# Sums moved between engines in a diffusion block on eight cores: squares folded by VectorE before one ones-matmul, and both spectrum sums on VectorE

## The chip, the cores and the metric

The kernel runs on all 8 cores of one Trainium2 chip. Each core computes 128 of the 1024 latent tokens and repeats the work that all tokens need. The metric is the device time of the slowest core, in microseconds, as the median of the runs. The engines are called TensorE (PE in the rows), VectorE (DVE), ScalarE (ACT), GpSimd (POOL) and SyncE (SP, which only issues transfers); SPq and ACTq are queues from which transfers are issued.

## What is computed

One layer of a diffusion block, in float32, on `x` (1024 tokens of 1024 channels) and `ctx` (256 context tokens):

```
hx = modulate(rmsnorm(x, g1), sh1, sc1)        # sh, sc, g: six vectors of silu(c) @ w_mod + b_mod
hc = modulate(rmsnorm(ctx, g1), csh1, csc1)
px = hx @ w_in                                 # columns of four mixers and four gates
A  : bg * dwconv3(cg * xin)                    # short gated conv
B  : softmax over a 2-D window of hx and all of hc, 8 heads
C  : x0 * (fft_conv(u, filter) + u * skip),  u = x1 * v after dwconv3
D  : silu(layernorm(dwconv31(a * sigmoid(g))))
x  = x + g1 * ((sum of gate_i * branch_i @ w_i) @ w_o)
x  = x + g2 * swiglu(modulate(rmsnorm(x, g2n), sh2, sc2))
```

Two pieces matter here. The rmsnorms of the context tokens and of a core's own tokens with their halo need a sum of squares over 1024 channels for 414 tokens. Those tokens lie in the free dimension and the channels on partitions, as 8 tiles of 128, so the sum over a tile's partitions is a matmul with a matrix of ones. Branch C multiplies the spectrum of `u`, block by block of 128 tokens, with the filter's spectrum `kspec` (cosine and sine parts) and sums the eight products.

## The kernel before

The order of the work on every engine is written out by hand, with semaphores between engines. Weights come as 107 chunks of 1 MB, listed in `CHUNKS`; SyncE issues them in that order, each waiting until the memory it will fill is free (`chunk_load`), so one load that must wait holds up all behind it. The stages:

1. Start. The token tiles `xr` and eight chunks of the modulation weights (`mod_w`) are loaded. ScalarE squares, VectorE sums. `mod_rows` (L601) and `mod_columns` (L617) on TensorE turn `silu(c) @ w_mod` into columns; `mod_take` (L1357) on VectorE reads these; then ScalarE makes `h_hi` and VectorE `h_lo` (L1388), two float parts of the normalised tokens. ScalarE issues three small loads, `dl`, `skip_row` and `w4`, after its eight squares.
2. Eight half steps `s` = 0 to 7 on TensorE over all 1024 tokens (matmuls of L681 to L683, three per tile and half). `conv3(s)` on VectorE takes each result; GpSimd splits the weights of the next ones (`split`, L552 to L555). Behind `s` = 1 stands `token_sums` (L649): eight float32 matmuls with ones over the eight tiles of squares `sq2`, for the 414 other tokens. VectorE waits for them behind `conv3(1)`, takes the root's argument (L1297), refines, and scales the context tokens (L1399); GpSimd then applies `aff` and `mod` to them in eight instructions (L564), ahead of its `split` for `s` = 4. From `s` = 2 the filter's blocks are transformed between (`lag_block`, L656, L665, L666), and from `s` = 4 the own tokens' chunks (`own_chunk`, L693).
3. Keys and values, then keys turned and queries made. The normalised queries lie in `qraw`.
4. The own-token stage, eight rounds `i` = 0 to 7 on TensorE: `own_chunk(NB + i)` (L693), `q_turn` in round 3, `u_turn`, `u_dft` (L825, L826), `gate_strips` (L601), and every second round `gate_row_sum` (L841). VectorE per round: `own_out` (L1492 to L1499), every second round `gate_row` (L1632), and `combine` (L1620 to L1625), which multiplies the spectrum with `kspec` into `pa` and `pb` and adds `pa` to `acca`. GpSimd adds `pb` to `accb` (L571). At the end VectorE makes the last two sums (L1642, L1644), for which the inverse transform waits.
5. Attention's scores (L875) and the sixteen gate chunks (L773), branches, output projection and the feed-forward part.

The chunk `("own", 8)`, used in round 4, goes to the 8 KB per partition from offset 20 KB. `qraw` and `qsq` lie there too, so its load waits for `s_qtr`, the turn of the queries in round 3.

Of the kernel before, what the change touches and what calls it, by code (L numbers as in the profile page):

```python
# [24 lines left out]
ALU = mybir.AluOpType  # L25
# [138 lines left out]
def layer_program(nc, w, xc, xown, vec, mats, deltas, skip, filt, w4, bias, gbias, out):  # L164
    with ExitStack() as ctx:
# [3 lines left out]
        def sem(name):  # L169
            return ctx.enter_context(nc.semaphore(name))  # L170
# [67 lines left out]
        kraw = [at(f"kraw{t}", kb, [P, DB]) for t, kb in enumerate((185, 187, 189, 191, 195, 197, 162))]  # L238
        v_tok = at("v_tok", 116, [P, KEYT, DB])
        kT = at("kT", 0, [P, NB, KEYS])  # L240
        qraw = at("qraw", 20, [P, DB])
        qsq = at("qsq", 22, [P, DB])
        qT = at("qT", 156, [P, NB, P])
        ksq = at("ksq", 158, [P, DB])
        kr = at("kr", 156, [P, 3, KEYT * HEADS])
# [86 lines left out]
        s_cs = sem("s_cs")  # L332
        s_sq = sem("s_sq")
        s_sq2 = sem("s_sq2")
        s_ss = sem("s_ss")
        s_sum = sem("s_sum")
        s_nv = sem("s_nv")
# [43 lines left out]
        s_utok = sem("s_utok")  # L381
        s_ud = sem("s_ud")
        s_prod = sem("s_prod")
        s_pim = sem("s_pim")
        s_hy = sem("s_hy")
        s_inv = sem("s_inv")
        s_zhy = sem("s_zhy")
# [88 lines left out]
        @block.sync  # L476
        def _(sp):
            def chunk_load(n):
                if CHUNKS[n][0] == "mod":
                    j = CHUNKS[n][1]  # L480
                    sp.dma_start(mod_w[j][:, :], w[n]).then_inc(s_raw[SLOTS + j], 16)
                    return
                if BEFORE[n] is not None:
                    sp.wait_ge(*freed(BEFORE[n]))
                elif CHUNKS[n] == ("u", 1):

                    sp.wait_ge(s_used, 7)
                elif CHUNKS[n] == ("late", 0):

                    sp.wait_ge(s_used, 8)  # L490
                elif CHUNKS[n] == ("own", 4):

                    sp.wait_ge(s_vmm, KEYT)
                elif CHUNKS[n] == ("own", 6):

                    sp.wait_ge(s_ktr, NB)
                elif CHUNKS[n] == ("own", 8):

                    sp.wait_ge(s_qtr, 1)
                elif CHUNKS[n] == ("gate", 4):  # L500

                    sp.wait_ge(s_prod, NBLK)
                elif CHUNKS[n] == ("gate", 3):

                    sp.wait_ge(s_utr, NBLK)
                elif CHUNKS[n] == ("gate", 6):

                    sp.wait_ge(s_pim, NBLK - 1)
                elif CHUNKS[n] == ("branch", 3):

                    sp.wait_ge(s_inv, 1)
                elif CHUNKS[n] == ("branch", 4):

                    sp.wait_ge(s_as, PAIRS)
                elif CHUNKS[n] == ("wo", 0):

                    sp.wait_ge(s_av, PAIRS)
                    sp.wait_ge(s_zhy, 1)
                elif CHUNKS[n] == ("wo", 2):

                    sp.wait_ge(s_used, rank(WHERE["gate", 15], read_by_pe))
                    sp.wait_ge(s_zcf, NB)
                elif CHUNKS[n] == ("fi", 4):

                    sp.wait_ge(s_yev, 8)
                sp.dma_start(raw[SLOT[n]][:, :], w[n]).then_inc(s_raw[SLOT[n]], 16)

            sp.dma_start(f_sb[:, :], filt).then_inc(s_filt, 16)
            for k in range(KT):
                sp.dma_start(xr[:, k, 0:T], xc[k][:, 0:T]).then_inc(s_x[k], 16)  # L530
            for n in range(len(CHUNKS)):
                chunk_load(n)
                if CHUNKS[n] == ("u", 1):
                    tokens = xc.rearrange("k p t -> p k t")
                    sp.dma_start(xr[:, :, T:TC], tokens[:, :, T:TC]).then_inc(s_xc, 16)
                    sp.dma_start(ho[:, :, :], tokens[:, :, TC:NT]).then_inc(s_xo, 16)
            for h in range(2):
                t = slice(h * HALF, (h + 1) * HALF)
                sp.wait_ge(s_yo, h + 1)
                sp.dma_start(out[:, t], x1n[:, t]).then_inc(s_out, 16)  # L540
            sp.wait_ge(s_out, 32)

        @block.gpsimd
        def _(pool):
            nc.gpsimd.memset(zero[:, :], 0.0).then_inc(s_gate0, 1)
            pool.wait_ge(s_gate0, 1)

            def split(s):
                place = arrived(pool, *([("u", s // 2), ("kv", (s - 8) // 2)][s >= 8]))
                part = place[:, s % 2 * 1024:(s % 2 + 1) * 1024]  # L550
                pool.wait_ge(*parts_read(s - 2))
                nc.gpsimd.tensor_tensor(zero[:, 1:2], zero[:, 0:1], zero[:, 0:1], ALU.add)  # L552
                nc.gpsimd.tensor_scalar(whi[:, s % 2, :], part, 1.0, 0.0, ALU.mult, ALU.add).then_inc(s_hi, 1)
                pool.wait_ge(s_hi, s + 1)
                nc.gpsimd.tensor_tensor(wlo[:, s % 2, :], part, whi[:, s % 2, :].bitcast(F32),  # L555
                                        ALU.subtract).then_inc(s_split, 1)


            pool.wait_ge(s_split, 2)
            for s in range(2, 4):  # L560
                split(s)
            pool.wait_ge(s_cy, 1)
            for k in range(KT):
                nc.gpsimd.tensor_scalar(xr[:, k, T:TC], xr[:, k, T:TC], aff[:, k, 1:2], mod[:, k, 1:2], ALU.mult,  # L564
                                        ALU.add).then_inc(s_ct, 1)
            for s in range(4, 16):
                split(s)

            for j in range(1, NBLK):
                pool.wait_ge(s_prod, j + 1)  # L570
                nc.gpsimd.tensor_tensor(accb[:, :, :], accb[:, :, :], pb[:, j % 2, :, :], ALU.add).then_inc(s_pim, 1)  # L571
                pool.wait_ge(s_pim, j)

        @block.tensor
        def _(pe):
# [68 lines left out]

            def token_sums():

                pe.wait_ge(s_sq2, 1)
                for k in range(KT):
                    mm = mmul(bank(7)[:, 0:NT - T], ones, sq2[:, k, :], start=k == 0, stop=k == KT - 1)  # L649
                mm.then_inc(s_sum, 1)  # L650


            def taps(b):
# [43 lines left out]
            for s in range(2 * NB):  # L697
# [3 lines left out]
                for k in range(KT):  # L701
                    if s == 0:
                        if k in (1, 2):
                            mod_rows(5 + k)
                        if k == 3:
                            mod_columns(3)
                        pe.wait_ge(s_hlo, k + 1)
                    if s == 1 and k == 0:
                        pe.wait_ge(s_mod, 3)
                    if k == 4 and s >= 5:  # L710
                        lag_block(2 * s - 7)
                    for half in range(2):
                        t = slice(half * HALF, (half + 1) * HALF)
                        c = slice(k * P, (k + 1) * P)
                        mm = mm3(bank(2 * (s % 2) + half), whi[:, s % 2, c], wlo[:, s % 2, c],
                                 h_hi[:, k, t], h_lo[:, k, t], k == 0, k == KT - 1)
                mm.then_inc(s_up, 1)
                if s == 2:
                    pe.wait_ge(s_const, 48)
                    pe.wait_ge(s_fh, 1)  # L720
                if s >= 2:
                    lag_block(s - 2 if s < 5 else 2 * s - 6)
                if s == 1:
                    token_sums()
                if s >= 4:
                    if s == 4:
                        pe.wait_ge(s_ho, 1)
# [316 lines left out]
        def _(act):  # L1044
# [30 lines left out]
            for k in range(KT):  # L1075
# [3 lines left out]
                func(sq[:, k % 2, :], xr[:, k, 0:T], ACT.Square).then_inc(s_sq, 1)  # L1079
                if k == 2:  # L1080
                    sin(0)
            for o, i in ((dl[:, :], deltas), (skip_row[:, :], skip), (w4_sb[:, :], w4)):
                act.dma_start(o, i).then_inc(s_const, 16)
            act.wait_ge(s_nv, 1)
            rsqrt(rstd[:, :], bank(4, width=T), D).then_inc(s_r0, 1)

# [11 lines left out]
            for k in range(KT):  # L1098
                if k == 4:
                    piece_hi(1)  # L1100
                    row_out(3)
                    act.wait_ge(s_mod, 3)
                act.wait_ge(s_xn, k + 1)
                func(h_hi[:, k, 0:T], xr[:, k, 0:T], ACT.Identity, bias=mod[:, k, 0:1]).then_inc(s_hh, 1)
# [173 lines left out]
        def _(dve):  # L1278
# [239 lines left out]
            for s in range(2 * NB):  # L1518
# [6 lines left out]
                conv3(s)  # L1525
                if s == 0:
                    filter_direction()
                if s == 1:
                    dve.wait_ge(s_sum, 2)
                    mean_eps(nv2[:, :], bank(7)[:, 0:NT - T], D).then_inc(s_nv, 1)  # L1530
                    dve.wait_ge(s_nv, 2)
                    token_scale()
# [80 lines left out]
            def combine(j):  # L1613

                dve.wait_ge(s_ud, j + 1)
                spectrum = bank(4 + 2 * (j % 2), 2).rearrange("p (r c) -> p r c", r=2)
                if j >= 3:
                    dve.wait_ge(s_pim, j - 2)
                dst = pb[:, j % 2, :, :] if j else accb
                own.mark(tt((pa if j else acca)[:, :, :], spectrum, kspec[:, j, :, :], ALU.mult))  # L1620
                tt(dst[:, 0, :], spectrum[:, 0, :], kspec[:, j, 1, :], ALU.mult)
                tt(dst[:, 1, :], spectrum[:, 1, :], kspec[:, j, 0, :], ALU.mult).then_inc(s_prod, 1)  # L1622
                own.wait()
                if j:
                    own.done(tt(acca[:, :, :], acca[:, :, :], pa[:, :, :], ALU.add))  # L1625

            def gate_row(g):
# [12 lines left out]
            combine(NBLK - 1)  # L1640
            gate_row(3)
            own.mark(tt(acca[:, 0, :], acca[:, 0, :], acca[:, 1, :], ALU.subtract))  # L1642
            dve.wait_ge(s_pim, NBLK - 1)
            tt(accb[:, 0, :], accb[:, 0, :], accb[:, 1, :], ALU.add).then_inc(s_hy, 1)  # L1644


# [328 lines left out]
```

## Time and profile before

| | before |
|---|---|
| median of 3 runs | 605.61 us (605.06 to 612.92) |
| profiled execution | 601.92 us |
| span of its slowest core (core 5) | 600.1 us |
| spans of the eight cores | 590.4 to 600.1 us |
| TensorE matmul busy | 548.2 us, 91% |
| VectorE busy | 430.6 us, 72% |
| ScalarE busy | 225.3 us, 38% |
| GpSimd busy | 81.4 us, 14% |
| mean granted TensorE clock, core 5 | 0.924 |
| GpSimd's seven sums, L571 | 22.4 us, 3205 ns each |
| ones-matmuls of the 414 tokens, L649 | 6.6 us |

The profile is that of core 5. Busy time of an engine that is not on the chain of work that ended last costs nothing. The granted clock is given as a share of TensorE's upper level of 2.4 GHz: 0.50 is its lower level, 1.2 GHz.

### The profile page before, as it was taken

To read this page: it belongs to the slowest core of one execution; us is meant where nothing else is said; L and a number is where in the kernel's file an instruction comes from. 1 tells how busy PE (TensorE), PEld (TensorE's weight loads), DVE (VectorE), ACT (ScalarE), POOL (GpSimd) and SP (SyncE) were. 2 spreads that over 40 slices of the span, in tenths; PEclk is the share of its full clock that TensorE was granted. 3 is DMA by queue.
4 is the path that set the end of the run, shared out by engine and by line. 5 is a ranking of instruction groups with operands and counts; after the bars stand their busy time and mean duration, and the time that the engine had idled before them with its cause. 6 is when DMAs were issued, how large, how long until landed. Compare 5 with 4: busy or idle time off the path is not lost.

```text
span 600.1 us, 6397 instructions; the slowest of 8 cores (590.4 to 600.1 us)
## 1 busy us (share of the span) xinstructions
PE 548.2 (91%) x2452; PEld 395.3 (66%) x2452; DVE 430.6 (72%) x637; ACT 225.3 (38%) x249; POOL 81.4 (14%) x62
## 2 busy tenths in 40 slices
PE   1467999999999999998998999999999869999996
PEld 0124778786787788886766655455558657888885
DVE  4888985785453799988363679783638879787884
ACT  2524520142332003003211123345766575666561
POOL 0000325204022053420003432000000000000000
PEclk9986989998899899999998999989898968888899
DMA  8994820032610603128887997976879997999800
GB/s 232 331 342 171 258 71 0 1 105 106 210 31 40 211 0 141 72 85 271 278 276 209 341 329 257 328 280 209 283 248 312 347 359 260 320 335 330 297 0 35
DMA packets 21120, 124.74 MB, mean 208 GB/s; under 512 B 2145, under 2 KB 4321, under 8 KB 7266
## 3 DMA queue, kind: packets, MB, share of 16 engines
q1 hardware_dynamic: 19072, 119.05, 59.6%
q10 hardware_dynamic: 2018, 5.29, 3.0%
q8 instruction: 19, 0.31, 0.2%
q14 instruction: 11, 0.09, 0.1%
HBM read 123.80 MB, written 0.52 MB: 207 GB/s over the span
## 4 chain that ended last, share of the span: by engine, by line
PE 83%; DMA 6%; DVE 5%; ACT 2%; SPq 2%; issue 1%; DVEq 0%; ACTq 0%
PE ps L681 17%; PE ps L683 16%; PE ps L682 16%; PE ps L773 11%; PE ps L693 8%; DMA mod_w<-in_w 5%; PE ps L579 2%; PE ps L601 2%; DVE raw_lo L1655 2%; PE ps L656 1%; PE ps L666 1%; PE ps L665 1%; PE ps L875 1%; PE ps L894 1%; DMA raw<-in_w 1%
## 5 line engine op out<-in xcount | busy, mean ns | idle before, releaser
L1655 DVE TENSOR_TENSOR raw_lo<-raw,raw_hi 128x2048 fp32r<-128x2048 f32 x45 | 101.6, 2288 | 19.4 <-ACT raw_hi L1046 19.2
L1046 ACT ACTIVATE raw_hi<-raw 128x2048 fp32r<-128x2048 f32 x45 | 84.9, 1909 | 20.7 <-PE ps L683 11.9
L773 PE MATMUL ps<-raw,ho 128*128 128x512 f32 x144 | 67.9, 626 | 0.0
L681 PE MATMUL ps<-h_hi,whi 128*128 128x512 f32 x128 | 55.5, 434 | 4.6 <-DVE h_lo L1388 4.6
L693 PEld LDWEIGHTS ps<-ho,raw 128*128 128x128 f32 x384 | 48.5, 196 | 8.4 <-issue 4.9
L683 PE MATMUL ps<-h_hi,wlo 128*128 128x512 f32 x128 | 52.2, 408 | 0.0
L682 PE MATMUL ps<-h_lo,whi 128*128 128x512 f32 x128 | 52.1, 407 | 0.0
L693 PE MATMUL ps<-ho,raw 128*128 128x130 f32 (+1 forms) x384 | 50.0, 290 | 1.9 <-DMA raw<-in_w 1.9
L773 PEld LDWEIGHTS ps<-raw,ho 128*128 128x128 f32 x144 | 27.9, 199 | 33.5 <-issue 33.5
L681 PE MATMUL ps<-whi,h_hi 128*128 128x512 f32 x112 | 45.2, 404 | 0.0
L683 PE MATMUL ps<-whi,h_lo 128*128 128x512 f32 x112 | 44.4, 397 | 0.0
L682 PE MATMUL ps<-wlo,h_hi 128*128 128x512 f32 x112 | 44.4, 397 | 0.0
L681 PE MATMUL ps<-raw_hi,h_hi 128*128 128x512 f32 x88 | 38.3, 435 | 0.9 <-DVE h_lo L1770 0.9
L682 PE MATMUL ps<-raw_lo,h_hi 128*128 128x512 f32 x88 | 37.1, 421 | 0.0
L683 PE MATMUL ps<-raw_hi,h_lo 128*128 128x512 f32 x88 | 37.1, 421 | 0.0
L1046 ACT ACT_TABLE_LOAD x28 | 35.9, 1283 | 2.8 <-PEq L1968 1.7
L555 POOL TENSOR_TENSOR wlo<-raw,whi 128x1024 fp32r<-128x1024 f32 x14 | 35.8, 2554 | 1.2
L1513 DVE SCALAR_TENSOR_TENSOR cfo<-cfm,v_sb,cfo 128x128 f32<-128x128 f32 x120 | 34.3, 360 | 0.0
L681 PEld LDWEIGHTS ps<-h_hi,whi 128*128 128x128 f32 x128 | 25.5, 199 | 13.3 <-issue 5.5
L571 POOL TENSOR_TENSOR accb<-accb,pb 128x1024 f32<-128x1024 f32 x7 | 22.4, 3205 | 78.8 <-DVE pb L1622 78.8
L1426 DVE SCALAR_TENSOR_TENSOR tap_t<-tapwin,ps 128x512 f32<-128x512 f32 x9 | 6.2, 688 | 36.8 <-PE ps L656 36.7
L1046 ACT ACTIVATE kspec<-ps 128x1024 f32<-128x1024 f32 x9 | 9.2, 1026 | 61.3 <-PE ps L666 61.3
(250 smaller groups left out, 976.7 us busy)
## 6 DMA issues: line engine op xcount, KB each, us to landing
raw<-in_w SPq DMA_DIRECT2D x99, 1024.0 KB, 8.5
mod_w<-in_w SPq DMA_DIRECT2D x8, 1024.0 KB, 28.2
xr<-in_xc SPq DMA_DIRECT2D x8, 512.0 KB, 13.0
a_b<-in_bias ACTq DMA_DIRECT2D x8, 320.0 KB, 7.5
xr<-in_xc SPq DMA_DIRECT2D x1, 1024.0 KB, 12.4
modr<-in_gbias ACTq DMA_DIRECT2D x1, 1024.0 KB, 13.3
ho<-in_xc SPq DMA_DIRECT2D x1, 632.0 KB, 14.3
xo_t<-in_xown ACTq DMA_DIRECT2D x1, 512.0 KB, 10.9
```

The source lines that it names most:

```text
L555: nc.gpsimd.tensor_tensor(wlo[:, s % 2, :], part, whi[:, s % 2, :].bitcast(F32), ALU.subtract).then_inc(s_split, 1)
L571: nc.gpsimd.tensor_tensor(accb[:, :, :], accb[:, :, :], pb[:, j % 2, :, :], ALU.add).then_inc(s_pim, 1)
L579: return nc.tensor.transpose(o, x, ident)
L601: mm = mmul(o[s, :], csp[:, 4 * kh + k, :], place[:, k * HALF:(k + 1) * HALF], start=kh == 0, stop=kh == 1, tile_position=(0, 32 * k))
L681: mmul(o, a_hi, b_hi, start=start, stop=False)
L682: mmul(o, a_hi, b_lo, start=False, stop=False)
L683: return mmul(o, a_lo, b_hi, start=False, stop=stop)
L693: mm = mmul(o, place[:, (KT * j + k) * P:(KT * j + k + 1) * P], ho[:, k, t0:t0 + width], start=k == 0, stop=k == KT - 1)
L773: mm = mmul(o, x[:, k0 + k, :], place[:, k * width:(k + 1) * width], start=start and k == 0, stop=stop and k == n - 1)
L1046: return nc.scalar.activation(o, i, f, **kw)
L1513: own.mark(stt(out=o, in0=x, scalar=wj, in1=o, op0=ALU.mult, op1=ALU.add))
L1655: tt(raw_lo[SLOT[WHERE[kind, i]]][:, :], place[:, :], hi_place(kind, i)[:, :].bitcast(F32), ALU.subtract).then_inc(s_lod, 1)
```

## The change

Six things are edited:

- `token_sums` is one matmul with ones instead of eight. VectorE first folds the eight tiles of `sq2` into one, by three additions (4, 2 and 1 tiles wide), behind `conv3(0)` and `filter_direction`. TensorE runs the one matmul inside `s` = 2, ahead of its fifth tile, no longer behind `s` = 1.
- The sum into `accb` is made by VectorE inside `combine`, ahead of that into `acca`. GpSimd has no work left in the own-token stage, and its semaphore `s_pim` goes.
- `qraw` and `qsq` move to offsets 14 and 16 KB, and the load of `("own", 8)` waits for nothing.
- The load of `("gate", 6)` waits for `s_hy` (VectorE's last sum) where it waited for GpSimd's last.
- `mod_columns(3)` is issued between the two halves of the third tile of `s` = 0, three matmuls earlier.
- ScalarE issues `dl`, `skip_row` and `w4` in the middle of the `h_hi` loop, behind `piece_hi(1)`.

```diff
-        qraw = at("qraw", 20, [P, DB])
-        qsq = at("qsq", 22, [P, DB])
+        qraw = at("qraw", 14, [P, DB])
+        qsq = at("qsq", 16, [P, DB])
...
-                elif CHUNKS[n] == ("own", 8):
-
-                    sp.wait_ge(s_qtr, 1)
...
                 elif CHUNKS[n] == ("gate", 6):
 
-                    sp.wait_ge(s_pim, NBLK - 1)
+                    sp.wait_ge(s_hy, 1)
...
-            for j in range(1, NBLK):
-                pool.wait_ge(s_prod, j + 1)
-                nc.gpsimd.tensor_tensor(accb[:, :, :], accb[:, :, :], pb[:, j % 2, :, :], ALU.add).then_inc(s_pim, 1)
-                pool.wait_ge(s_pim, j)
...
-                pe.wait_ge(s_sq2, 1)
-                for k in range(KT):
-                    mm = mmul(bank(7)[:, 0:NT - T], ones, sq2[:, k, :], start=k == 0, stop=k == KT - 1)
-                mm.then_inc(s_sum, 1)
+                pe.wait_ge(s_sqs, 1)
+                mmul(bank(7)[:, 0:NT - T], ones, sq2[:, 0, :], start=True, stop=True).then_inc(s_sum, 1)
...
-                        if k == 3:
-                            mod_columns(3)
                         pe.wait_ge(s_hlo, k + 1)
...
+                    if k == 4 and s == 2:
+                        token_sums()
...
                         mm = mm3(bank(2 * (s % 2) + half), whi[:, s % 2, c], wlo[:, s % 2, c],
                                  h_hi[:, k, t], h_lo[:, k, t], k == 0, k == KT - 1)
+                        if s == 0 and k == 2 and half == 0:
+                            mod_columns(3)
...
-                if s == 1:
-                    token_sums()
...
-            for o, i in ((dl[:, :], deltas), (skip_row[:, :], skip), (w4_sb[:, :], w4)):
-                act.dma_start(o, i).then_inc(s_const, 16)
             act.wait_ge(s_nv, 1)
...
                 if k == 4:
                     piece_hi(1)
+                    for o, i in ((dl[:, :], deltas), (skip_row[:, :], skip), (w4_sb[:, :], w4)):
+                        act.dma_start(o, i).then_inc(s_const, 16)
                     row_out(3)
...
                 if s == 0:
                     filter_direction()
+                    dve.wait_ge(s_sq2, 1)
+                    own.done(tt(sq2[:, 0:4, :], sq2[:, 0:4, :], sq2[:, 4:8, :], ALU.add))
+                    own.done(tt(sq2[:, 0:2, :], sq2[:, 0:2, :], sq2[:, 2:4, :], ALU.add))
+                    tt(sq2[:, 0, :], sq2[:, 0, :], sq2[:, 1, :], ALU.add).then_inc(s_sqs, 1)
...
-                if j >= 3:
-                    dve.wait_ge(s_pim, j - 2)
...
                 if j:
+                    dve.wait_ge(s_prod, j + 1)
+                    tt(accb[:, :, :], accb[:, :, :], pb[:, j % 2, :, :], ALU.add)
                     own.done(tt(acca[:, :, :], acca[:, :, :], pa[:, :, :], ALU.add))
...
             own.mark(tt(acca[:, 0, :], acca[:, 0, :], acca[:, 1, :], ALU.subtract))
-            dve.wait_ge(s_pim, NBLK - 1)
             tt(accb[:, 0, :], accb[:, 0, :], accb[:, 1, :], ALU.add).then_inc(s_hy, 1)
```

## Rows read from the trace of the kernel before

**Rows 1.** Page, chain that ended last: share of the span by engine.

```profile
PE 83%; DMA 6%; DVE 5%; ACT 2%; SPq 2%; issue 1%; DVEq 0%; ACTq 0%
```

**Rows 2.** Transfers of 22 to 30, then 30 to 36 us: queue, packets, MB, share.

```profile
q10 hardware_dynamic: 122, 0.24, 8.0%
...
DMA packets 414, 2.07 MB, mean 345 GB/s; under 512 B 58, under 2 KB 58, under 8 KB 196
q10 hardware_dynamic: 168, 0.28, 16.6%
```

**Rows 3.** Timeline, 40 to 60 us: start, us, engine, line, instruction, count [idle before <-releaser].

```profile
40.05 6.07 DVE L1369 SCALAR_TENSOR_TENSOR xr<-xr,aff,rstd 128x1024 f32<-128x1024 f32 x5
42.90 1.93 PE L601 MATMUL ps<-mod_w,csp 128*32 128x512 f32 x8 [1.85 <-DMA mod_w<-in_w]
...
47.46 0.23 DVE L1357 TENSOR_TENSOR mod<-ps,v_sb 128x4 f32<-128x4 f32 x2 [1.33 <-PE ps L617]
...
57.47 0.60 ACT L1046 ACTIVATE mrow<-ps 128x512 f32<-128x512 f32 x1 [4.53 <-PE ps L601]
58.60 1.09 PEld L617 LDWEIGHTS ps<-v_sb,mrow 128*128 128x128 f32 x8
59.82 0.23 DVE L1357 TENSOR_TENSOR mod<-ps,v_sb 128x4 f32<-128x4 f32 x2 [1.10 <-PE ps L617]
```

**Rows 4.** Timeline of TensorE, 80 to 98 us.

```profile
80.60 6.56 PE L649 MATMUL ps<-sq,m_sb 128*128 128x414 f32 x16
97.89 1.02 PE L656 MATMUL ps<-w_sb,f_h 128*128 128x512 f32 x2
```

**Rows 5.** Windows: length, busy PE, PEld, DVE, ACT, POOL, clock, DMA share, GB/s.

```profile
81.00:85.00 4.00, 4.00 (x11) 2.16 (x10) 3.92 (x6) 0.00 (x0) 3.47 (x3) 0.81 0.00 0
85.00:99.00 14.00, 14.00 (x59) 10.61 (x58) 6.25 (x8) 2.62 (x3) 5.11 (x10) 1.00 0.21 75
324.00:327.10 3.10, 3.10 (x14) 3.10 (x15) 0.00 (x0) 0.00 (x0) 1.40 (x1) 0.50 0.97 277
```

**Rows 6.** Timeline of VectorE and GpSimd, 78 to 128 us.

```profile
78.64 1.36 DVE L1418 TENSOR_TENSOR f_h<-f_h,v_sb 128x1152 f32<-128x1152 f32 x1
92.81 4.31 POOL L564 TENSOR_SCALAR xr<-xr,aff,mod 128x256 f32<-128x256 f32 x8 [8.26 <-DVE xr L1399]
99.50 2.41 POOL L555 TENSOR_TENSOR wlo<-raw,whi 128x1024 fp32r<-128x1024 f32 x1
99.73 2.72 DVE L1431 SCALAR_TENSOR_TENSOR tap_t<-skip_row,v_sb,tap_t 1x512 f32<-1x512 f32 x1
...
127.75 0.74 DVE L1431 SCALAR_TENSOR_TENSOR tap_t<-skip_row,v_sb,tap_t 1x512 f32<-1x512 f32 x1
```

**Rows 7.** Timeline of SyncE's queue and of TensorE, 300 to 334 us.

```profile
300.67 0.33 SPq L526 DMA_DIRECT2D raw<-in_w  x1
317.19 0.80 SPq L526 DMA_DIRECT2D raw<-in_w  x2
...
324.00 5.41 PE L693 MATMUL ps<-ho,raw 128*128 128x130 f32 x32 [1.85 <-DMA raw<-in_w]
333.09 3.84 PE L693 MATMUL ps<-ho,raw 128*128 128x130 f32 x32
```

**Rows 8.** Timeline of VectorE and TensorE, 337 to 366 us.

```profile
337.35 0.41 DVE L1495 TENSOR_TENSOR z<-own_t 128x128 f32<-128x128 f32 x1 [1.94 <-ACT own_t L1046]
345.91 0.29 DVE L1492 TENSOR_TENSOR own_t<-own_t,ps 128x130 f32<-128x130 f32 x1 [3.19 <-ACT own_t L1046]
361.18 1.22 DVE L1625 TENSOR_TENSOR acca<-acca,pa 128x1024 f32<-128x1024 f32 x1
362.43 0.69 DVE L1632 TENSOR_TENSOR modr<-ps,modr 128x512 f32<-128x512 f32 x1
363.04 2.11 DVE L1642 TENSOR_TENSOR acca<-acca 128x512 f32<-128x512 f32 x1
...
363.22 1.77 PE L875 MATMUL ps<-kT,qT 64*128 64x512 f32 x8 [0.86 <-issue]
```

More of the change, by code:

```diff
@@ L334, in layer_program @@
         s_sq2 = sem("s_sq2")
+        s_sqs = sem("s_sqs")
         s_ss = sem("s_ss")
@@ L383, in layer_program @@
         s_prod = sem("s_prod")
-        s_pim = sem("s_pim")
         s_hy = sem("s_hy")
```

## Prediction

> **What bounds the kernel.** I read the chain of work that ended last first. TensorE holds 83% of it and transfers 6% [rows 1], so an edit is worth what it takes off TensorE, or off the few places where TensorE waits. The list of TensorE's waits then gave these places, and the timelines around them the order in which things happen. From 81 to 99 us TensorE was busy without a gap [rows 5], and its timeline is like that up to the values' copies: there a matmul removed is time removed, as long as VectorE and GpSimd keep ahead. In the start a modulation chunk is waited for [rows 3]. In the own-token stage one load comes late [rows 7], and the stage ends on a short wait for VectorE [rows 8].
>
> **The small loads, moved.** `dl` and `w4` are 128 rows of 512 floats, about 0.26 MB each, and are the 0.24 + 0.28 = 0.52 MB that the second queue moved between 22 and 36 us. The transfer engines were full then, at 345 GB/s [rows 2], so the modulation chunks behind stood back 0.52 / 0.345 = 1.5 us. TensorE waited 1.85 us for one of them at 42.90. The reader behind it is `mod_take` at 47.46, for which VectorE, free at 46.12, waited 1.33 us [rows 3]. VectorE's own work before it also starts a little earlier, so I take 1.4 us off; bounds 0, if VectorE's row of work is the limit after all, and 1.5. In their new place the three issues fill ScalarE's time ahead of `row_out(3)`, where it sat idle 4.53 us [rows 3]. The load queue was empty then, since the chunks had landed, and their readers stand behind `s` = 2. Without that idle time they would cost their issue, about 1.5 us.
>
> **`mod_columns(3)`, moved.** Its input was ready at 58.07, but its weights load began at 58.60, behind matmuls, and VectorE waited 1.10 us for the result [rows 3]. Three matmuls earlier it starts right after 58.07: 0.45 us off, bounds 0 and 0.53. The matmuls that now come after it fill time in which TensorE waits for `h_lo` anyway.
>
> **The sum of squares.** Eight ones-matmuls, 16 recorded passes, take 6.56 us without a gap; one takes an eighth, 0.82. The rows give 5.74 us off [rows 4]. But they ran in a stretch at granted clock 0.81, and from 85 us it was 1.00 with TensorE just as busy [rows 5]. If such a stretch keeps its length, other matmuls now fill its 5.7 us; the matmuls removed are then worth 5.74 x 0.81 = 4.7 us. I take 4.9, bounds 4.7 and 5.7. The Trainium skill ("TensorE: Matmul & The Clock Gate", section "Seeing it yourself") says that the limiter of a loaded die takes the clock to 13/16 and holds it there while the load lasts. By that rule the sum would be 5.7; the trace agrees with the level but not with its duration, since 0.81 ended under full load.
>
> What VectorE pays for it: three additions of 1656, 828 and 414 elements. 1024 elements take 1.22 us (L1625) [rows 8], so in proportion 1.97 + 0.99 + 0.49 = 3.45 us. They start at 80.0, behind L1418 [rows 6]. The squares are ready by then, as TensorE began its sums at 80.60 without a wait [rows 4]. GpSimd's `split` starts at about 81 as well, and an operation of VectorE with two inputs in the local memory seems to wait out one of GpSimd: L1431 took 2.72 us beside L555 and 0.74 without it [rows 6]. So I allow 1.3 us more, ending at 84.8. TensorE wants the folded tile at `k` = 4 of `s` = 2, half of a step that took 97.89 - 87.16 = 10.7 us [rows 4], hence near 86: hidden by 1 us. The Trainium skill ("SBUF — State Buffer", on the shared port pair) has it that the pair is locked for a whole instruction and the loser is blocked; by it the additions could take up to one L555, 2.4 us, more and end at 86, still about when they are wanted.
>
> What is late next: `conv3(1)` starts at 84.8 instead of 80.8, and with it the chain root, L1399, the eight L564 and `split` for `s` = 4. L564 ended at 97.1, 4.0 us later is 101.1, and a split ends some 3.7 us after that (L555 at 2.41 [rows 6], the one-input L553 ahead of it at about half, and the gaps), at 104.8. TensorE wanted it at about 112.4 (97.89 plus a filter block, a step of 10.7 and two more filter matmul groups), and now, 4.9 us earlier, at 107.5. Hidden by 2.7 us; if that cover is gone, each further microsecond costs one.
>
> **The load of `own` 8.** SyncE issued a chunk at 300.67 and then nothing until the queries were turned, at 317.19; TensorE waited 1.85 us for the data, and ran the chunk in 5.41 us, where the same work elsewhere takes 3.84 [rows 7]. The granted clock was 0.50, the lower level of 1.2 GHz, from 324.0 to 327.1, after an idle stretch [rows 5]. Issued at about 301, the chunk lands long before 322. This takes off 1.85 + 1.57 = 3.4 us; bounds 1.85 (the clock falls anyway) and 3.4. Everything behind it in the queue is issued as soon as its memory is free, and TensorE showed no later load wait in the stage. `gate` 6 is issued 2 us later (behind `s_hy`) but used some 25 us after that.
>
> **The adds into `accb`.** Seven additions like L1625, 1.22 us each, 8.5 us in all, go from GpSimd to VectorE [rows 8]. Within the stage VectorE sat idle 1.94 us ahead of odd and 3.19 ahead of even rounds' `own_out` [rows 8], so one addition per round is hidden. Not so at the end: `combine(6)` and `combine(7)` run back to back, then `gate_row(3)` (L1632), and `scores(0)` needs that. TensorE was already waiting there, 0.86 us, until 363.22 [rows 8]. Two additions more make 2 x 1.22 = 2.45 us on the path. L1642 took 2.11 us, beside GpSimd's last sum; alone it is about 0.7, so `s_hy` comes only 1 us later and the inverse is covered by two gate chunks. The wait of 3.3 us may also drop the clock as above [rows 5]: about 3.4 us at half speed, 1.7 us. I take 1.1 for it, bounds 0 and 1.7.
>
> **Sum.** 1.4 + 0.45 + 4.9 + 3.4 = 10.15 off, 2.45 + 1.1 = 3.55 on: 6.6 us off. Some cores do not wait for `own` 8, but these have the shorter spans. Core 5 goes from 600.1 to 593.5, its execution from 601.92 to 595.3. The median of the runs stands 3.7 us above the profiled execution; less 6.6 it is 599.0.
>
> **Rivals.**
> 1. VectorE bounds the own-token stage. The seven additions and their waits land on the path, 8.5 us, and hide the gain at `own` 8, as TensorE then waits for VectorE instead. Sum: 6.75 off, 8.5 on, 607.4: slower. It decides when VectorE's idle time per round is under the 1.22 us added; the rows show 1.94 and 3.19 [rows 8], so 0.7 us more per round would do it. Chance 5%.
> 2. The late `conv3(1)` reaches TensorE: folded tile or `split` for `s` = 4 late by 3 us beyond their cover. Against it stand 1 and 2.7 us of cover; for it the lock between VectorE and GpSimd [rows 6]. 602. Chance 13%.
> 3. Freeing `own` 8 brings nothing: the chunk waits in a full queue, or the clock falls elsewhere. 602.4. The queue is empty for some microseconds before 317. Chance 8%.
> 4. All at their good ends: 1.5 + 0.5 + 5.7 + 3.4 off, 2.45 on, 8.7 off, with the 0.81 stretches shifted in our favour 3 us more: 594. Chance 17%.
>
> **How the numbers follow.** The forecast holds 57%, its own range 596 to 601.5 from the bounds above. The range of 594 to 604 holds the forecast and rivals 2 and 3; it leaves out rival 1, some half of rival 4 and the worse end of rival 2, together about 17%. 2% of 605.6 is 12.1 us, about what a measurement of this kernel tells from no change: below 593.5 is faster, 10%; above 617.7 slower, 3%; the rest within. All rivals but the far end of 4 lie within.
>
> **What would show it.** L649 with 2 records instead of 16, inside `s` = 2, with no wait before it; `conv3(1)` starting some 4 us behind TensorE's end of `s` = 1 and no TensorE wait for L555 at `s` = 4; the modulation wait near 41; SyncE issuing two chunks at about 299 in place of one; L693 all near 3.84 us; the wait before the first L875 at about 3.3 us, with the clock row behind it saying 0.50 or 1.00; L1642 near 0.7. The forecast is wrong if TensorE shows new waits on VectorE in rounds 1 to 6, or on GpSimd before 125 us.

## The result and the profile after

| | before | after |
|---|---|---|
| median of the runs made side by side | 607.22 us (604.12 to 619.43, 11 runs) | 602.50 us (600.71 to 617.16, 11 runs) |
| profiled execution | 601.92 us | 602.50 us |
| span of its slowest core | 600.1 us (core 5) | 600.7 us (core 6) |
| VectorE busy | 430.6 us | 443.5 us |
| GpSimd busy | 81.4 us | 61.6 us |

The ratio of after to before is 0.9936, 95% interval 0.9908 to 0.9965: 3.9 us faster (2.1 to 5.6). The forecast was 6.6 us. 602.5 lies inside the range of 594 to 604 but outside the forecast's own of 596 to 601.5. The direction was right, but the gain is six tenths of what the sum gave. The profiled execution of before, on which the sum was built, lies 2.2 us below the shortest of its eleven timed ones. So the two profiles are compared stage by stage here, and never by their ends.

In some executions the clock of one die falls for the whole run; such executions are left out of the ratios, and where a chip did this in nearly every run, only the cores of its undisturbed die are compared ("undisturbed cores" below: the median over executions of the slowest core of such a die).

The page of the changed kernel (core 6), first part and the chain by engine:

```profile
span 600.7 us, 6370 instructions; the slowest of 8 cores (592.4 to 600.7 us)
PE 548.5 (91%) x2438; PEld 396.4 (66%) x2438; DVE 443.5 (74%) x647; ACT 224.9 (37%) x249; POOL 61.6 (10%) x55
...
PE 85%; DMA 5%; DVE 5%; ACT 2%; SPq 2%; issue 1%; DVEq 0%; ACTq 0%
```

TensorE's share of the chain rose from 83 to 85% and that of the transfers fell from 6 to 5%, against [rows 1].

The start, its timeline, which answers to [rows 3]:

```profile
39.54 1.06 PE L593 MATMUL ps<-mod_w,csp 128*32 128x512 f32 x8 [0.67 <-DMA mod_w<-in_w]
...
45.05 0.22 DVE L1347 TENSOR_TENSOR mod<-ps,v_sb 128x4 f32<-128x4 f32 x2
...
55.51 0.97 PEld L609 LDWEIGHTS ps<-v_sb,mrow 128*128 128x128 f32 x8 [0.26 <-ACT mrow L1036]
55.53 1.04 PE L609 MATMUL ps<-v_sb,mrow 128*128 128x2 f32 x8
56.61 0.23 DVE L1347 TENSOR_TENSOR mod<-ps,v_sb 128x4 f32<-128x4 f32 x2 [0.45 <-PE ps L609]
```

The wait for a modulation chunk is 0.67 us where it was 1.85; VectorE reads the first columns without a wait where it waited 1.33, and the last after 0.45 where it waited 1.10. `mod_columns(3)` now waits for its input, no longer behind matmuls.

The squares' fold, timeline of VectorE, GpSimd and TensorE (other rows left out), which answers to [rows 4] and [rows 6]:

```profile
76.70 1.88 DVE L1519 TENSOR_TENSOR sq<-sq 128x1656 f32<-128x1656 f32 x1
...
78.59 1.05 POOL L550 TENSOR_SCALAR whi<-raw 128x1024 fp32r<-128x1024 f32 x1
78.61 1.90 DVE L1520 TENSOR_TENSOR sq<-sq 128x828 f32<-128x828 f32 x1
79.72 3.03 POOL L552 TENSOR_TENSOR wlo<-raw,whi 128x1024 fp32r<-128x1024 f32 x1
80.54 2.66 DVE L1521 TENSOR_TENSOR sq<-sq 128x414 f32<-128x414 f32 x1
...
83.52 0.86 PE L640 MATMUL ps<-sq,m_sb 128*128 128x414 f32 x2
```

Two records stand where there were sixteen, inside `s` = 2, and TensorE did not wait. But the fold ended at 83.20, 0.3 us before it was read; a full microsecond of cover was forecast. The three additions took 6.5 us, not 4.75: the smallest, of 414 elements, took 2.66 us beside GpSimd's L552.

Freeing `own` 8, timeline of TensorE in rounds 3 to 5, which answers to [rows 7]:

```profile
306.69 3.84 PE L683 MATMUL ps<-ho,raw 128*128 128x130 f32 x32
...
315.79 3.74 PE L683 MATMUL ps<-ho,raw 128*128 128x130 f32 x32
...
323.21 3.84 PE L683 MATMUL ps<-ho,raw 128*128 128x130 f32 x32
```

The wait and the slow chunk (5.41 us) are gone, on all eight cores.

The end of the own-token stage, timeline of VectorE and TensorE, which answers to [rows 8], and the windows behind it (length, busy PE, PEld, DVE, ACT, POOL, clock, DMA share, GB/s):

```profile
347.91 1.23 DVE L1618 TENSOR_TENSOR accb<-accb,pb 128x1024 f32<-128x1024 f32 x1
...
348.89 3.60 PE L763 MATMUL ps<-raw,ho 128*128 128x512 f32 x8
349.06 1.22 DVE L1619 TENSOR_TENSOR acca<-acca,pa 128x1024 f32<-128x1024 f32 x1
350.31 1.22 DVE L1612 TENSOR_TENSOR pa<-ps,kspec 128x1024 f32<-128x1024 f32 x1
...
352.83 1.23 DVE L1618 TENSOR_TENSOR accb<-accb,pb 128x1024 f32<-128x1024 f32 x1
353.98 1.22 DVE L1619 TENSOR_TENSOR acca<-acca,pa 128x1024 f32<-128x1024 f32 x1
355.23 0.69 DVE L1626 TENSOR_TENSOR modr<-ps,modr 128x512 f32<-128x512 f32 x1
355.83 0.68 DVE L1636 TENSOR_TENSOR acca<-acca 128x512 f32<-128x512 f32 x1
356.02 3.36 PE L865 MATMUL ps<-kT,qT 64*128 64x512 f32 x8 [3.54 <-DVE modr L1626]
```

```profile
355.00:360.00 5.00, 3.98 (x9) 1.77 (x10) 3.00 (x7) 0.00 (x0) 0.00 (x0) 0.53 0.90 370
360.00:366.00 6.00, 6.00 (x13) 2.49 (x12) 5.54 (x18) 4.15 (x6) 0.00 (x0) 0.82 0.98 281
```

VectorE makes four sums and the last row of the gates, with the products of `combine(7)` between, and TensorE waits 3.54 us for `modr`, where it waited 0.86. Then its clock is at 0.50: the first eight score matmuls take 3.36 us where they took 1.77.

Where the time went, as the start of a stage on TensorE, mean over the eight cores of each profile, after less before:

| stage begins | after less before, us | forecast, us |
|---|---|---|
| `s` = 1 | -1.4 | -1.85 |
| `s` = 2 | -6.8 | |
| `s` = 3 | -6.1 | -6.75 |
| own-token stage, round 0 | -4.6 | -6.75 |
| round 5 | -6.6 | -10.15 |
| scores | -3.9 | -7.7 |
| second pair of heads' scores | -1.7 | -6.6 |
| end of the span | +1.0 | -6.6 |

Between `s` = 3 and round 0 the matmuls are the same in both, and 1.5 us were lost: the mean core has 49 us at clock 0.81 there where it had 38. From round 0 to round 5 2.0 us are won, from round 5 to the scores 2.7 lost, and behind them another 2.2. The last 2.7 us go after that, in stages that the change does not touch. The mean core has 128 us at 0.81 there where it had 110, and 193 us in the whole span where it had 161. So this pair of profiles can't show the gain at its ends. Whether the change itself brings more time at 0.81 is answered by e5 and e6.

### The profile page after: what moved, and what is told of

It reads as the page before. It is cut to its first block, busy times and chain, and to the rows that moved or that the text cites. A ratio compares the mean times of both kernels' runs of the same rounds, so it can differ in the third digit from the quotient of the medians.

```text
span 600.7 us, 6370 instructions; the slowest of 8 cores (592.4 to 600.7 us)
## 1 busy us (share of the span) xinstructions
PE 548.5 (91%) x2438; PEld 396.4 (66%) x2438; DVE 443.5 (74%) x647; ACT 224.9 (37%) x249; POOL 61.6 (10%) x55
## 4 chain that ended last, share of the span: by engine, by line
PE 85%; DMA 5%; DVE 5%; ACT 2%; SPq 2%; issue 1%; DVEq 0%; ACTq 0%
PE ps L671 18%; PE ps L673 17%; PE ps L672 17%; PE ps L763 11%; PE ps L683 8%; DMA raw<-in_w 5%; PE ps L571 2%; PE ps L593 2%; PE ps L865 1%; PE ps L655 1%; PE ps L646 1%; PE ps L656 1%; PE ps L884 1%; SPq L481 1%; SPq L527 1%
## 5 line engine op out<-in xcount | busy, mean ns | idle before, releaser
L763 PE MATMUL ps<-raw,ho 128*128 128x512 f32 x144 | 71.1, 651 | 0.0
L683 PEld LDWEIGHTS ps<-ho,raw 128*128 128x128 f32 x384 | 47.0, 190 | 6.2 <-issue 6.2
L683 PE MATMUL ps<-ho,raw 128*128 128x130 f32 (+1 forms) x384 | 48.4, 284 | 0.0
L552 POOL TENSOR_TENSOR wlo<-raw,whi 128x1024 fp32r<-128x1024 f32 x14 | 37.0, 2641 | 1.2
L672 PEld LDWEIGHTS ps<-h_lo,whi 128*128 128x128 f32 x128 | 25.7, 201 | 6.3 <-issue 1.5
```

Of the source, the lines that this page charges most:

```text
L672: mmul(o, a_hi, b_lo, start=False, stop=False)
L683: mm = mmul(o, place[:, (KT * j + k) * P:(KT * j + k + 1) * P], ho[:, k, t0:t0 + width], start=k == 0, stop=k == KT - 1)
L763: mm = mmul(o, x[:, k0 + k, :], place[:, k * width:(k + 1) * width], start=start and k == 0, stop=stop and k == n - 1)
```

## The experiments

### The sums back on GpSimd (e1), the row of the gates first (e2), eight ones-matmuls (e3), own 8 alone (e4)

These four ran on one chip, before at 613.31 us there; no interval can be given. The changed kernel itself did not run on it. Its better die is not free of clock 0.81 either: in e1 cores 0 to 3 had it for 116 to 126 us, cores 4 to 7 for 265. Medians, and undisturbed cores in brackets, which here means that better die: before 613.31 (590.9), e1 605.09 (584.0), e2 604.92 (585.1), e3 613.35 (591.8), e4 612.11 (590.0).

**e1_pool_adds**, the changed kernel with the additions into `accb` back on GpSimd:

```diff
+            for j in range(1, NBLK):
+                pool.wait_ge(s_prod, j + 1)
+                nc.gpsimd.tensor_tensor(accb[:, :, :], accb[:, :, :], pb[:, j % 2, :, :], ALU.add).then_inc(s_pim, 1)
...
-                    dve.wait_ge(s_prod, j + 1)
-                    tt(accb[:, :, :], accb[:, :, :], pb[:, j % 2, :, :], ALU.add)
```

> The changed kernel, but GpSimd makes the seven sums into accb again, as before; all else stays changed. Theory 1 (the gain is lost at the first scores: two additions on the path, and the wait drops the clock to 0.50): the wait ahead of the first scores goes from 3.5 back to 0.9 us, no 0.50 stretch behind it, and the kernel is 4 to 5.5 us faster than the changed one, a ratio of 0.985 to 0.988 to the kernel before. Theory 2 (whatever time is removed comes back as longer stretches at 0.81): 1 to 2 us faster, 0.990 to 0.992, with more 0.81 time than the changed kernel.

Timeline of its core 1:

```profile
345.96 1.22 DVE L1625 TENSOR_TENSOR acca<-acca,pa 128x1024 f32<-128x1024 f32 x1
346.18 3.19 POOL L569 TENSOR_TENSOR accb<-accb,pb 128x1024 f32<-128x1024 f32 x1 [0.38 <-DVE pb L1622]
347.21 0.69 DVE L1632 TENSOR_TENSOR modr<-ps,modr 128x512 f32<-128x512 f32 x1
347.81 2.11 DVE L1642 TENSOR_TENSOR acca<-acca 128x512 f32<-128x512 f32 x1
348.00 1.77 PE L871 MATMUL ps<-kT,qT 64*128 64x512 f32 x8 [0.86 <-issue]
```

The wait is 0.86 us again and the score matmuls take 1.77. It is 8.2 us below before (6.9 on undisturbed cores). Set against the whole change on the other chips (2.9 to 3.9 us), the rest without this move is worth about twice as much.

**e2_row_first**, the changed kernel with the row of the gates behind the last products and ahead of the last sums:

```diff
+                if j == NBLK - 1:
+                    gate_row(3)
+                    dve.wait_ge(s_rtaken, 4)
+                    own.done(tt(accb[:, :, :], accb[:, :, :], pb[:, (j - 1) % 2, :, :], ALU.add))
...
-                    tt(accb[:, :, :], accb[:, :, :], pb[:, j % 2, :, :], ALU.add)
+                    if j != NBLK - 2:
+                        tt(accb[:, :, :], accb[:, :, :], pb[:, j % 2, :, :], ALU.add)
...
-            gate_row(3)
```

> The changed kernel with VectorE's tail in another order: gate_row(3) directly behind the products of combine(7), and the additions of pb of combine(6) and combine(7) behind it. Same work. Theory 1: TensorE no longer waits for gate_row(3) by more than about 0.3 us, the clock stays at 1.00, and the kernel is 4.5 to 6 us faster than the changed one, ratio 0.984 to 0.987. Theory 2: 1 to 2 us faster, 0.990 to 0.992.

8.4 us below before (5.8 on undisturbed cores). What costs is not that VectorE adds, but what stands ahead of `modr`. The same run shows the fold alone: on its core 6 TensorE was late with `s` = 1, so GpSimd split later.

```profile
76.20 1.88 DVE L1519 TENSOR_TENSOR sq<-sq 128x1656 f32<-128x1656 f32 x1
78.11 1.02 DVE L1520 TENSOR_TENSOR sq<-sq 128x828 f32<-128x828 f32 x1
79.16 0.59 DVE L1521 TENSOR_TENSOR sq<-sq 128x414 f32<-128x414 f32 x1
...
80.03 1.04 POOL L550 TENSOR_SCALAR whi<-raw 128x1024 fp32r<-128x1024 f32 x1
81.16 2.41 POOL L552 TENSOR_TENSOR wlo<-raw,whi 128x1024 fp32r<-128x1024 f32 x1
```

3.5 us in all, as the proportion from L1625 had it, against 6.5 beside GpSimd: 0.59 became 2.66, and L552 3.03 instead of 2.41. Both lose. In the first profile of the changed kernel L552 ended at 82.75 and L1521 at 83.20, about its own 0.59 us behind. The Trainium skill ("SBUF — State Buffer", section "Terms", on the shared port pair) says that the pair is locked for a whole instruction; these rows agree.

**e3_eight_sums**, the changed kernel with the fold undone:

```diff
-                pe.wait_ge(s_sqs, 1)
-                mmul(bank(7)[:, 0:NT - T], ones, sq2[:, 0, :], start=True, stop=True).then_inc(s_sum, 1)
+                pe.wait_ge(s_sq2, 1)
+                for k in range(KT):
+                    mm = mmul(bank(7)[:, 0:NT - T], ones, sq2[:, k, :], start=k == 0, stop=k == KT - 1)
+                mm.then_inc(s_sum, 1)
```

> The changed kernel with the eight matmuls with ones back behind s = 1 and VectorE's folding taken out. Step of the prediction: TensorE reaches s = 3 some 4.9 us later than in the changed kernel, and the kernel is 4.9 us slower, ratio about 1.002 to the kernel before. Theory 2: TensorE is 4.9 us later at s = 3, but only 2 to 3 us of it are left at the end, ratio 0.997 to 0.999.

As slow as before, or 0.9 us slower on undisturbed cores. So the rest of the change about balances out, and the fold is the net gain. Its size in the time is 3.9 us only if the changed kernel's gain on its own chip is set against this one; no run has both on one chip.

**e4_own8_alone**, the kernel before with only this load freed:

```diff
-        qraw = at("qraw", 20, [P, DB])
-        qsq = at("qsq", 22, [P, DB])
+        qraw = at("qraw", 14, [P, DB])
+        qsq = at("qsq", 16, [P, DB])
...
-                elif CHUNKS[n] == ("own", 8):
-
-                    sp.wait_ge(s_qtr, 1)
```

> The kernel before with only qraw and qsq moved and the load of own 8 freed. Step of the prediction: on the cores that waited 1.6 to 2.1 us for it, L693 of round 4 takes 3.8 us again and they are 3.4 us earlier behind it; ratio 0.994 to 0.996, since other cores, which never waited, bound the time in part. Theory 2: 0.997 to 1.000, with more 0.81 time behind it. No wait for gate_row(3) over 0.9 us.

1.2 us below before (0.9 on undisturbed cores), not 3.4.

### Both kernels again, the sums alone (e7), the start undone (e8)

Another chip, before at 581.82 us. No core of the traces of e5, e6 and e7 has any time at clock 0.81.

**e5_before_again** is the kernel before, unedited, for a trace of that chip.

> The kernel before, unchanged, for its spans and clocks core by core on the chip of the next runs. Ratio 1.000 within 0.3%. Theory 3 (of each two neighbouring cores one waits for own 8 and the other does not, so that the wait is not on the slowest core of every execution): one core of each pair shows the wait of 1.6 to 2.1 us ahead of L693 in round 4, and the cores without it are the slowest ones in part of the executions.

Ratio 0.9994 (0.9977 to 1.0010). Its own-token rounds show who waits for `own` 8. Core 0, then core 1, timeline:

```profile
306.00 12.75 SPq L526 DMA_DIRECT2D raw<-in_w  x8
310.80 3.83 PE L693 MATMUL ps<-ho,raw 128*128 128x130 f32 x32
```

```profile
309.37 4.32 SPq L526 DMA_DIRECT2D raw<-in_w  x6
315.88 4.33 PE L693 MATMUL ps<-ho,raw 128*128 128x130 f32 x23 [1.55 <-DMA raw<-in_w]
```

Times count from each core's own first instruction. Core 0 issues at 306.0 and needs the data 4.8 us later, without a wait. Core 1 is 3.4 us further on by its own count when it issues, and waits to 315.88, 6.5 us after its issue. The windows (same columns as above) show its transfers slow at first, 96 GB/s up to 313, where core 0 moved 258 and then 432 after its issue:

```profile
309.00:313.00 4.00, 3.49 (x20) 1.34 (x17) 2.53 (x6) 1.79 (x4) 0.59 (x1) 1.00 0.26 96
```

```profile
306.00:310.00 4.00, 3.28 (x17) 1.14 (x16) 2.89 (x6) 1.94 (x4) 0.23 (x1) 1.00 0.63 258
310.00:314.00 4.00, 4.00 (x30) 3.34 (x31) 2.01 (x3) 0.00 (x0) 2.98 (x1) 1.00 1.04 432
```

In both profiles of before it is the later core of each neighbouring pair that comes to round 4 late, by 1.4 to 2.2 us: cores 0, 2, 5, 6 in the first, 1, 3, 5, 7 here. The earlier one comes at most 0.4 late; core 2 here lost another 0.65 inside the round. So the wait makes slow cores slower. That a pair shares what feeds its transfers fits this, but was not tested, and the traces give the two cores no common clock by which their transfers could be laid side by side.

**e6_after_again** is the changed kernel, unedited.

> The changed kernel, unchanged, on the same chip as the runs beside it. Ratio 0.991 to 0.997. Theory 2 (removed time comes back as 0.81 time): its mean granted clock over its runs is lower than that of the kernel before by about 0.01, as in the first pair of profiles. If the first pair was chance: the two clocks agree to 0.004.

Ratio 0.9951 (0.9934 to 0.9967), 2.9 us. The mean granted clock is 0.977 in both kernels, and neither has time at 0.81. So the change does not bring that time with it here, and the larger share of it in the first pair of profiles need not come from the change. The gain stays under 3.9 us even without it, so that time is not what makes the forecast miss. Here rival 2 is seen in part: TensorE waits for the folded squares on all eight cores, by about 1.55 us. Timeline of core 1:

```profile
83.39 2.64 DVE L1521 TENSOR_TENSOR sq<-sq 128x414 f32<-128x414 f32 x1
...
86.09 0.96 PE L640 MATMUL ps<-sq,m_sb 128*128 128x414 f32 x2 [1.57 <-DVE sq L1521]
```

TensorE gets from `s` = 1 to `s` = 2 5.26 us sooner and gives 2.17 back by `s` = 3 (the wait and the one matmul); 3.1 remain. On the first chip TensorE was at clock 0.81 for 11 of the 12.4 us of `s` = 1, while the fold took as long (6.5 us there, 6.3 here), which hid it. And the clock behind the wait at the scores is not the same on all cores. Core 1, then core 2, timeline and window:

```profile
350.14 3.36 PE L865 MATMUL ps<-kT,qT 64*128 64x512 f32 x8 [3.54 <-DVE modr L1626]
350.00:354.00 4.00, 3.86 (x9) 1.77 (x10) 2.03 (x6) 0.00 (x0) 0.00 (x0) 0.50 1.01 408
```

```profile
348.21 1.77 PE L865 MATMUL ps<-kT,qT 64*128 64x512 f32 x8 [3.54 <-DVE modr L1626]
350.00:354.00 4.00, 4.00 (x10) 1.85 (x11) 3.34 (x9) 2.36 (x5) 0.00 (x0) 1.00 0.94 256
```

After the same wait of 3.54 us five cores dropped to 0.50, three did not. The stage from one pair's scores to the next took 12.1 us on the three. On core 0, with 0.50 for 3.4 us, it took 13.7; on the four that had 0.50 for 6.8 us, 14.8 to 14.9.

**e7_adds_alone**, the kernel before with only the seven additions moved to VectorE (and the load of `gate` 6 behind `s_hy`, as in the changed kernel):

```diff
-            for j in range(1, NBLK):
-                pool.wait_ge(s_prod, j + 1)
-                nc.gpsimd.tensor_tensor(accb[:, :, :], accb[:, :, :], pb[:, j % 2, :, :], ALU.add).then_inc(s_pim, 1)
...
+                    dve.wait_ge(s_prod, j + 1)
+                    tt(accb[:, :, :], accb[:, :, :], pb[:, j % 2, :, :], ALU.add)
```

> The kernel before with only the seven sums into accb moved to VectorE. Theory 1: the wait ahead of the first scores is 3.3 to 3.5 us, the clock falls to 0.50 behind it on most cores, and the kernel is 3.6 to 4.5 us slower, ratio 1.006 to 1.0075. Rival (VectorE bounds the whole stage): TensorE also waits in rounds 1 to 6, ratio over 1.010.

Ratio 1.0083 (1.0065 to 1.0100): 4.8 us slower. Timeline of core 1:

```profile
360.03 2.41 PE L870 MATMUL ps<-kT,qT 64*128 64x512 f32 x6 [3.54 <-DVE modr L1627]
```

The way from round 7 to the scores is 16.74 us on all cores, against 14.06, so 2.68 us; all the rest lies behind the wait, 13.5 to 15.0 us where before had 12.1. In the rounds themselves next to nothing was added: round 4 took 7.57 us where its load came in time, against 7.51. Rival 1 falls. But cores 1 and 4, the two slowest, took 10.6 us for round 4, where a waiting core of before took at most 9.2: after waits of 2.12 and 1.84 us for `own` 8 their clock was at 0.50 for 6.8 us, twice as long as before. Two other cores waited 1.96 and 1.47 us and kept 1.00. So some of the 4.8 us may be this. The mean core lost 2.7 us ahead of the scores and 1.9 behind.

**e8_start_undone**, the changed kernel with both edits of the start undone:

```diff
+                        if k == 3:
+                            mod_columns(3)
...
-                        if s == 0 and k == 2 and half == 0:
-                            mod_columns(3)
...
+            for o, i in ((dl[:, :], deltas), (skip_row[:, :], skip), (w4_sb[:, :], w4)):
+                act.dma_start(o, i).then_inc(s_const, 16)
             act.wait_ge(s_nv, 1)
```

> The changed kernel with the small loads back behind the squares and mod_columns(3) back at k = 3. Step of the prediction: TensorE's first h matmul 1.4 us later than in the changed kernel, s = 1 at 1.85 us later, and 1.85 us slower in the end, a ratio 0.003 above that of the changed kernel. Theory 2: no difference at the end.

Ratio 0.9962 (0.9943 to 0.9982), by which it is 0.6 us worse than e6 (0.9 on undisturbed cores, 576.8 against 575.9). On TensorE `s` = 1 begins 1.55 us later in the mean of the cores. The intervals overlap, so the size in the total stays uncertain, between nothing and 1.85.

### A third chip: the changed kernel (f1), the row first (f2), the ones-matmul later as well (f3), own 8 alone (f4)

Before 582.25 us there, undisturbed cores 578.8.

**f1_after_third** is the changed kernel, unedited.

> The changed kernel as it is, to have it beside the next three on one chip. Where the chip gives little time at clock 0.81, TensorE should again wait about 1.5 us for the folded squares inside s = 2, and wait 3.5 us ahead of the scores with 0.50 behind it on some cores. Ratio to before 0.995, as on the chip before this one, or 0.9936 as on the first; both are within 0.991 to 0.997.

Ratio 0.9933 (0.9895 to 0.9971); undisturbed cores 574.7. Seven of eight cores had 14.8 to 15.0 us from one pair's scores to the next, the eighth 12.1.

**f2_row_first_again** is the kernel of e2.

> The changed kernel with the last row of the gates made ahead of the last two additions into accb. It was run once on a chip with one slower die, without an interval. Theory (the additions cost the changed kernel what stands ahead of scores(0), and the clock behind it): the way from own 11 to the scores is 13.13 us on all cores where the changed kernel has 16.73, there is no stretch at 0.50 behind it, and the ratio to before is 0.986 to 0.989, that is 3.5 to 5 us better than the changed kernel. Rival (the time won there comes back as time at 0.81 in the later stages): the way to the scores is as short, but the ratio is within 0.002 of the changed kernel's.

Ratio 0.9853 (0.9812 to 0.9894); undisturbed cores 570.9, 3.8 us below f1 and 7.9 below before. Timeline of core 1:

```profile
345.10 0.68 DVE L1631 TENSOR_TENSOR modr<-ps,modr 128x512 f32<-128x512 f32 x1
345.82 1.22 DVE L1619 TENSOR_TENSOR accb<-accb,pb 128x1024 f32<-128x1024 f32 x1
346.01 1.77 PE L865 MATMUL ps<-kT,qT 64*128 64x512 f32 x8
```

TensorE no longer waits for `modr`: 13.13 us from round 7 to the scores on every core, less than before's 14.06. Behind them it is 13.3 us, 1.25 more than before's 12.1, with waits of 0.21 and 0.47 us for VectorE's `a_s` and `a_pt`, as its additions now stand there. The time won against the changed kernel did not come back as time at 0.81, which no core of this trace has; the rival falls. This version beats both kernels.

**f3_row_first_sum_later**, f2 with the ones-matmul two tiles later:

```diff
-                    if k == 4 and s == 2:
+                    if k == 6 and s == 2:
                         token_sums()
```

> The kernel before this one, with the single ones-matmul ahead of the seventh tile of s = 2, no longer the fifth: 2.7 us later. Theory (the fold is late by 1.5 us because VectorE and GpSimd hold each other up): TensorE does not wait for it any more, the step s = 2 is 1.5 us shorter where the clock is 1.00 (0.6 to 1.5 on a chip with more throttling), and the ratio is lower by 0.001 to 0.0025. Rival (what waits for the sum, the context tokens and through them the weights' split for s = 4, is now late): TensorE shows a wait at s = 4 and the ratio is the same or higher.

Undisturbed cores 570.5, 0.4 us below f2, without an interval. The wait for the fold went, and `s` = 2 became 1.8 us shorter. But 1.4 came back at `s` = 4, of which this row of core 5 shows 0.83:

```profile
103.61 0.50 PE L671 MATMUL ps<-h_hi,whi 128*128 128x512 f32 x1 [0.83 <-POOL wlo L552]
```

It is what rival 2 named: the split for `s` = 4 stands on GpSimd behind the context tokens, which wait for the sum.

**f4_own8_alone_again** is the kernel of e4.

> The kernel before with only qraw and qsq moved and the load of own 8 freed. Two executions of the kernel before, on two chips, show the wait for this load on one core of each neighbouring pair. Theory A (those cores were the last ones, as on the chip where spans were 577 on them and 570 on the others): the slowest core gains the wait and the slow clock behind it, 3 to 3.5 us, ratio 0.994 to 0.995. Theory B (the core that did not wait is close behind, and the transfers of both then move together): 1 to 1.5 us as in the first run of it, ratio 0.998.

There is no ratio for it. Undisturbed cores: 575.8, 3.0 us below before, while the mean of all cores of such dies fell by 1.0 only (574.7 to 573.7). That fits theory A: it is mainly the later core of a pair that gains, and that is the one that sets the time.

## Why the prediction was right or wrong

The mechanisms that the sum names were all seen, and the sum of their sizes was too high. The step that failed worst is the price of the wait ahead of the scores, 3.55 us forecast and 4.8 measured. Each of the three gains came in lower as well, on some chip or all.

**The scores' wait: size wrong.** "Two additions more make 2 x 1.22 = 2.45 us on the path" holds, 2.68 measured. "I take 1.1 for the clock, bounds 0 and 1.7" is the term that failed: behind the wait a core loses nothing or 1.4 to 3.0 us, most lose something, and the slowest core is likely among those. 3.4 us of half speed were counted. Some cores had just that and lost about 1.65 us, as counted, but others had 0.50 for 6.8 us and lost 2.6 to 2.9 (e6, e7, f1). That case lay outside the bounds. Together 4.8 us (e7) for 3.55 forecast, part of it perhaps at `own` 8 instead; undoing it in f2 gave 3.8 to 4.7 us.

**The load of own 8: near on one chip, too large on another.** The wait and the slow chunk went on every core. 3.4 us stand against 3.0 (f4, no interval) and 0.9 to 1.2 (e4). The step read one core; the mean core won 2.0 us, as half the cores never waited. "These have the shorter spans" was right within each pair. Why the gain was smaller in e4 is open. That chip spent more time at 0.81, as the first one did; no run isolates this.

**The sums: right on TensorE, cover too thin.** 5.4 us were won up to `s` = 2 and 0.7 given back: 4.7 for 4.9. The term that missed is "1.3 us more" for the lock: it was 3.0, from 6.5 against 3.5. On the first chip that used up the cover of 1 us to the last 0.3. In e6 and f1 it cost 1.55 us of waiting, and the fold's net worth was 3.1 us on TensorE; in e1 and e2 four cores waited 0.6 to 0.8 us. The late chain to `s` = 4 was hidden, as said, but by less than 2.7 us: in f3 the sum came 1.0 us later and `s` = 4 was reached 1.8 us sooner than in f2, and of these 2.8 us TensorE lost 1.4.

**The start: mechanism right, size high.** 1.85 forecast, 1.4 on TensorE in the first pair of profiles and 1.55 in e8 against e6, 0.6 to 0.9 in the time.

**The rivals.** VectorE does not bound the rounds (rival 1), freeing `own` 8 does bring something (rival 3), and nothing came in at its good end (rival 4). Rival 2 is half true: the folded tile was not late on the first chip, but on every other chip it was, on all cores or on some; and on none was the split for `s` = 4 late in the changed kernel.

**The whole.** The measured terms are 3.1 to 4.7 (sums), 0.6 to 0.9 (start), 0.9 to 3.0 (own 8) and 4.8 the other way, so from 0.2 slower to 3.8 faster. The three chips gave 2.9 to 3.9 us faster, at the good end of it and at the top a little above. Which of the terms fell short by how much on the first chip stays open. The terms were not all measured on one chip, and a core that no longer waits for a load does not carry the clock's fall alone, so they need not add up. The base was weak too: the sum assumed that the median stands 3.7 us above the profile of before, where eleven runs put it 5.3 above. Of the 3.5 us between 599.0 and 602.5, 1.6 are this.

## What to carry to other kernels

When work is moved to an engine with idle time, look at what that engine issues last before another engine needs it: seven additions cost next to nothing in the rounds and up to 4.8 us at the end, and moving one short row ahead of them gave nearly all of it back. A wait of TensorE is priced with the clock behind it, as a cost that some cores have and others not, and counted in full for the slowest: up to 3 us here. A cover of one microsecond for work of VectorE was too little when GpSimd worked in local memory beside it. And it shrank where TensorE's clock was higher, as the fold took 6.5 us at 0.81 and 6.3 at 1.00.

## What the runs showed of the hardware

After the same idle stretch of 3.54 us TensorE's granted clock was 0.50 on five cores and 1.00 on three of one execution (e6); what decides it is not in these traces. Where it fell, 0.50 lasted 3.4 or 6.8 us. In the traces of e5, e6 and e7 all eight cores ran without any time at 0.81, while on the first the mean core had it for 161 to 193 us of some 596. An addition of 414 elements took 0.59 us alone and 2.66 beside GpSimd's two-input operation, which itself went from 2.41 to 3.03. The kernel before took 607, 582, 582 and 613 us (591 on the better die) on four chips, with mean granted clocks of 0.93 on the first and 0.98 on undisturbed dies of the middle two: terms of one microsecond differ between chips.
